# Work moved across the seam between a mixer and a routed expert stage: requests, conversions and the first routing's norm

**Profiler page.** How to read it: one execution, slowest core, us unless ns; L and a number is a source line. 1 busy time by engine, 2 the same in 40 slices (tenths; PEclk the granted TensorE clock), 3 DMA queues, 4 the chain that set the end, 5 groups by cost and what they waited for, 6 DMA issues and landing times.

```text
span 3332.1 us, 45211 instructions; the slowest of 8 cores (3300.0 to 3332.1 us)
## 1 busy us (share of the span) xinstructions
PE 2587.3 (78%) x13117; PEld 1202.5 (36%) x13117; DVE 1988.0 (60%) x5481; ACT 1126.0 (34%) x1793; POOL 70.9 (2%) x118
## 2 busy tenths in 40 slices
PE   8364656572333659999988999997999999899996
PEld 1122222231122324444443444453444444344442
DVE  0223535454988426888855788884678886433223
ACT  0244342532234412244543234444224443311111
POOL 0100000001000000000000000000000000000000
PEclk9687778676655779999999999998999999999998
DMA  9888957649997795567775557677556677666662
GB/s 284 183 112 115 144 113 84 79 120 182 110 155 150 206 179 182 171 203 214 227 220 180 178 167 215 214 228 209 181 168 193 204 226 228 196 191 191 191 191 89
DMA packets 427986, 588.91 MB, mean 177 GB/s; under 512 B 17834, under 2 KB 283722, under 8 KB 419298
## 3 DMA queue, kind: packets, MB, share of 16 engines
q1 hardware_dynamic: 372980, 412.89, 41.7%
q0 software_dynamic: 45552, 106.01, 22.5%
q10 hardware_dynamic: 9216, 67.11, 5.8%
HBM read 580.21 MB, written 156.30 MB: 221 GB/s over the span
## 4 chain that ended last, share of the span: by engine, by line
PE 56%; DVE 16%; DMA 12%; issue 9%; ACT 5%; SPq 1%; DVEq 1%; POOL 0%; ACTq 0%; POOLq 0%
PE pp_psU L1230 21%; PE pp_psV L1244 20%; PE pp_psR L1177 3%; PE pp_psW L1211 3%; PE pp_psP L497 2%; DMA gate_scr<-sb_Wst 2%; PE pp_psG L597 2%; DVE sb_hotB L1525 2%; DVE sb_hotB L1528 2%; PE pp_psP L257 2%; DMA sb_xf<-x_scr 2%; DMA sb_wm<-w_mod 2%; DMA sb_U<-uv_scr 1%; DMA sb_wq<-wq_scr 1%; DMA sb_rg_g<-xp 1%
## 5 line engine op out<-in xcount | busy, mean ns | idle before, releaser
L1230 PE MATMUL pp_psU<-sb_h2T,sb_U 128*128 128x512 bf16 x4096 | 991.0, 386 | 25.2 <-DMA sb_U<-uv_scr 19.6
L1244 PE MATMUL pp_psV<-sb_V,sb_P 128*128 128x512 bf16 x4096 | 978.3, 382 | 29.0 <-DVE sb_acc L1552 15.1
L1340 ACT ACTIVATE sb_gl<-pp_psU 128x512 bf16<-128x512 f32 x512 | 304.6, 597 | 1089.1 <-PE pp_psU L1230 1088.7
L1244 PEld LDWEIGHTS pp_psV<-sb_V,sb_P 128*128 128x128 bf16 x4096 | 399.1, 98 | 502.9 <-issue 51.2
L1230 PEld LDWEIGHTS pp_psU<-sb_h2T,sb_U 128*128 128x128 bf16 x4096 | 399.1, 99 | 488.9 <-issue 56.9
L1552 DVE TENSOR_TENSOR sb_acc<-pp_psV,sb_acc 128x512 f32<-128x512 f32 x480 | 329.4, 686 | 382.9 <-PE pp_psV L1244 380.0
L1327 ACT ACTIVATE sb_Wst<-pp_psW 128x512 bf16<-128x512 f32 x512 | 277.4, 595 | 255.1 <-PE pp_psW L1211 205.1
L1211 PE MATMUL pp_psW<-sb_hotA,sb_hotB 128*128 128x128 bf16 x2048 | 184.5, 239 | 172.3 <-DVE sb_hotB L1528 124.7
L1538 DVE TENSOR_TENSOR sb_P<-sb_gl,sb_Wc 128x1024 bf16<-128x1024 bf16 x256 | 176.1, 688 | 221.5 <-ACT sb_gl L1340 207.3
L1211 PEld LDWEIGHTS pp_psW<-sb_hotA,sb_hotB 128*128 128x128 bf16 x2048 | 148.2, 106 | 248.3 <-issue 216.8
L1525 DVE TENSOR_TENSOR sb_hotB<-sb_iota,sb_ijgT 128x1024 bf16<-128x1024 bf16 x256 | 174.3, 681 | 20.9 <-ACT sb_ijgT L1317 10.5
(11 more groups left out here) (193 smaller groups left out, 2308.7 us busy)
## 6 DMA issues: line engine op xcount, KB each, us to landing
sb_U<-uv_scr SPq DMA_DIRECT2D x512, 256.0 KB, 4.5
sb_V<-uv_scr SPq DMA_DIRECT2D x128, 1024.0 KB, 5.8
gate_scr<-sb_Wst ACTq DMA_DIRECT2D x64, 1024.0 KB, 5.2
sb_Wc<-gate_scr SPq DMA_DIRECT2D x64, 1024.0 KB, 9.3
uv_scr<-peer_ut POOLq DMA_DIRECT2D x16, 2048.0 KB, 44.3
uv_scr<-peer_v POOLq DMA_DIRECT2D x16, 2048.0 KB, 61.8
sb_wm<-w_mod SPq DMA_DIRECT2D x24, 1024.0 KB, 14.9
sb_wq<-wq_scr SPq DMA_DIRECT2D x48, 256.0 KB, 5.5
```

The lines of the kernel that those rows point to most:

```text
L1230: mm = pe.matmul(psU[n % 2][:], lhsT=U[n % 4][:, kc, :], rhs=h2T[g % 2][:, kc, :], start=(kc == 0), stop=(kc == KC - 1))
L1244: mm = pe.matmul(psV[n % 2][:], lhsT=P[ch % 2][:, b, k * 128:(k + 1) * 128], rhs=V[(2 * ch + cols) % 3][:, b, :], start=(b == 0), stop=(b ...
L1340: S.then_inc(act.activation(out=gl[n // 2 % 2][:, n % 2, :], in_=psU[n % 2][:], func=AF.Gelu_apprx_tanh), "gelu", n)
```

**Old kernel.**

| stretch, us | PE busy | DVE busy | ACT busy | granted PE clock | DMA share | GB/s |
|---|---|---|---|---|---|---|
| 700-800 | 43.75 | 45.88 | 16.08 | 0.64 | 0.64 | 194 |
| 800-900 | 42.06 | 92.61 | 23.92 | 0.74 | 1.01 | 110 |
| 900-1000 | 29.25 | 89.61 | 35.38 | 0.50 | 1.03 | 147 |
| 1000-1100 | 37.16 | 91.28 | 44.84 | 0.50 | 0.72 | 153 |
| 1100-1200 | 65.84 | 23.18 | 34.23 | 0.77 | 0.93 | 191 |
| 1200-1300 | 69.89 | 46.96 | 16.50 | 0.85 | 0.78 | 190 |
| 1300-1400 | 100.00 | 79.76 | 28.17 | 1.00 | 0.57 | 175 |
| whole span | 2587.3 | 1988.0 | 1126.0 | 0.876 | | 177 |

**Task.**

```python
def trunk_layer(x, mods, lw, attend, h0_f, h0_b):
    sh1, sc1, ga1, sh2, sc2, ga2 = mods
    h = modulated_norm(x, g_mix, sh1, sc1)
    q, k, v, xr, yg = mixer_inputs(h, w_in, conv_w, conv_b)
    o_att = attend(q, k, v, attn_sink)
    o_rnn, hf, hb = rglru_mixer(xr, yg, ...)
    mix = jnp.concatenate([o_att, o_rnn], axis=-1)
    x = x + ga1 * jnp.einsum('bsm,md->bsd', mix, w_out)
    h2 = modulated_norm(x, g_ffn, sh2, sc2)
    x = x + ga2 * peer(h2, pq, psk, pu, pv)
    return x, k, v, hf, hb
# peer: q = h2 @ w_query; two top-16 of 128 keys per head; top-16 of their sums;
# softmax g; sum over the chosen of 16,384 experts of g * gelu(h2 . u) * v
```

**Modification.**

- The four x1 tiles of group 0 are requested by GpSimd's queue once the latent's last input projection has run, behind the mixer's conversions, into the place of memory that the input weights have left. ScalarE takes their statistics after the latent's front, VectorE normalises them between the latent's front and its output projection; the results lie in the four U buffers until they are transposed.
- The shift, scale and gain rows of that norm are requested in the mixer; only the gate row is left behind it.
- Two more conversions run in each attention; the first routing keeps 8 of 12.
- In the passes the first two query weights are requested 8 instead of 3 blocks ahead; queries, choices and one-hot work start 2 half-blocks later (the choice's spacing a little closer).
- The first expert weights (U) wait for the last transpose of group 0.

```diff
@@ -33,15 +33,15 @@
 LAG = 1
 
 AT_NORM = lambda k: 2 + 6 * k
-AT_QUERY = lambda c: 28 + 4 * c
-
-AT_TOP = lambda k, step: (97, 114, 150, 186)[k] + (step if k == 0 else 2 * step)
-AT_HOT = lambda k, b: (115, 151, 187, 223)[k] + (b * 36 // 16 if k < 3 else b * 19 // 16)
+AT_QUERY = lambda c: 30 + 4 * c
+
+AT_TOP = lambda k, step: (99, 116, 151, 186)[k] + (step if k == 0 else 2 * step)
+AT_HOT = lambda k, b: (117, 152, 187, 223)[k] + (b * 35 // 16 if k < 3 else b * 19 // 16)
 
 AT_FINAL = lambda k: 7 + 4 * k
 
 
-ROUTE_CONV = 12
+ROUTE_CONV = 8
 PASS_CONV = 4
 AT_CONV = lambda i: 30 + 40 * i
 
...
@@ -365,12 +365,17 @@
                 S.wait_ge(pool, *CONV_AT[i])
                 convert(i)
 
+            residual_over(pool, 0, range(TPG))
+            S.wait_ge(pool, "pj", (1, len(units(1)) - 1))
+            for k in range(TPG):
+                load_x1(0, k)
+
 
 
         CONV_AT = []
         for s in range(2):
             CONV_AT += [("gy", (s, 1, 0)), ("qk", (s, ("q", 0, 1))), ("qk", (s, ("q", 0, 4))), ("qk", (s, ("q", 1, 3))), ("kv", (s, 3))]
-            CONV_AT += [("pv", (s, it)) for it in (0, 3, 6)]
+            CONV_AT += [("pv", (s, it)) for it in (0, 2, 4, 6, 8)]
 
...
@@ -407,6 +412,8 @@
                 else:
                     for tl in range(NXT, 8):
                         load_x(1, tl)
+                    S.wait_ge(sp, "xn", (1, 7))
+                    sp_load_mods(0, "B", ga=False)
                     S.wait_ge(sp, "rnn_t")
                     S.then_inc(sp.dma_start(out=rn_d, in_=rnn_t[:]), "o_rn", by=16)
...
@@ -629,6 +636,8 @@
         def act_mixer():
             for s in range(2):
                 act_front(s)
+            for k in range(TPG):
+                act_norm(0, k)
 
         def act_unit(s, x):
...
@@ -751,6 +760,9 @@
             S.then_inc(dve.tensor_scalar(out=hb[:], in0=fvec[:, 20:36], scalar1=0.5, scalar2=None, op0=ALU.mult), "dve_const", "hb")
             for s in range(2):
                 dve_front(s)
+                if s == 1:
+                    for k in range(TPG):
+                        dve_norm(0, k)
                 dve_out(s)
 
         def dve_front(s):
...
@@ -1027,11 +1040,15 @@
 
             return x1t[:] if g else acc[:, k, :]
 
+        def h2b_tile(g, k):
+
+            return h2b[k % 2][:] if g else U[k][:].rearrange("p k e -> p (k e)")
+
 
         def sp_experts():
             mixer_over(sp)
             S.then_inc(sp.dma_start(out=GFb[:], in_=gfin_d.to_broadcast([128, D])), "c_gfb", by=16)
-            sp_load_mods(0, "B")
+            sp_load_mods(0, "B", pro=False)
 
             def load_u(n):
...
@@ -1068,7 +1085,8 @@
             for i in range(4):
                 S.then_inc(sp.dma_start(out=wq0_buf(i), in_=wq16_d[i * 512:(i + 1) * 512, :].rearrange("(j p) x -> p j x", p=128)),
                            "wq0all", i, by=16)
-            wq_at = {AT_QUERY(c) // 2 - 3: c for c in range(16)}
+            wq_at = {AT_QUERY(c) // 2 - (3 if c >= 2 else 8): c for c in range(16)}
+            S.wait_ge(sp, "h2tp", (0, TPG - 1))
             for n in range(3):
                 load_u(n)
             load_w(0)
...
@@ -1103,6 +1121,10 @@
             S.then_inc(sp.dma_start(out=wq[c % 2][:], in_=wq16_d[c * 128:(c + 1) * 128, :].rearrange("p (k e) -> p k e", k=KC)),
                        f"wq{c % 2}", (g, c), by=16)
 
+        def load_x1(g, k):
+            t = g * TPG + k
+            S.then_inc(pool.dma_start(out=x1_tile(g, k), in_=x1_d[t * 128:(t + 1) * 128, :]), f"x1t{k}", g, by=16)
+
 
         def pool_route(g):
             yield 0
...
@@ -1115,12 +1137,12 @@
                 S.then_inc(pool.dma_start(out=Gb[:], in_=row[:, D:2 * D].to_broadcast([128, D])), "m_g2", by=16)
             for k in range(TPG):
                 yield max(0, AT_NORM(k) - 3)
-                t = g * TPG + k
                 if g > 0 and k > 0:
                     S.wait_ge(pool, "h2b", (g, k - 1))
                 elif g > 0:
                     S.wait_ge(pool, "h2b", (g - 1, TPG - 1))
-                S.then_inc(pool.dma_start(out=x1_tile(g, k), in_=x1_d[t * 128:(t + 1) * 128, :]), f"x1t{k}", g, by=16)
+                if g > 0:
+                    load_x1(g, k)
             if g == 0:
                 S.then_inc(pool.dma_start(out=skT[:], in_=skT_d.rearrange("p (a b) -> p a b", a=16)), "c_skT", by=16)
                 S.then_inc(pool.dma_start(out=iota16[:], in_=iota_d.rearrange("p (j x) -> p j x", j=16)), "c_iota", by=16)
...
@@ -1164,7 +1186,7 @@
                 elif g > 0:
                     S.wait_ge(pe, "ijgT", (g - 1, TPG - 1))
                 for kc in range(KC):
-                    tp = pe.transpose(psRb[:, kc * 128:(kc + 1) * 128], h2b[t % 2][:, kc * 128:(kc + 1) * 128], identb[:])
+                    tp = pe.transpose(psRb[:, kc * 128:(kc + 1) * 128], h2b_tile(g, k)[:, kc * 128:(kc + 1) * 128], identb[:])
                 S.then_inc(tp, "h2tp", (g, k))
             S.wait_ge(pe, "c_skT")
 
...
@@ -1250,14 +1272,18 @@
             passes(pe_block, lambda g: [pe_route(g), pe_hot(g)], lambda g: iter(()))
 
 
+        def act_norm(g, k):
+            S.wait_ge(act, f"x1t{k}", g)
+            if g * TPG + k > 0:
+                S.wait_ge(act, "sB_rs", (g, k - 1) if k > 0 else (g - 1, TPG - 1))
+            act_stats(x1_tile(g, k), stB, "sB", (g, k))
+
         def act_route(g):
             for k in range(TPG):
                 yield AT_NORM(k) + 1
-                S.wait_ge(act, f"x1t{k}", g)
-                if g * TPG + k > 0:
-                    S.wait_ge(act, "sB_rs", (g, k - 1) if k > 0 else (g - 1, TPG - 1))
-                act_stats(x1_tile(g, k), stB, "sB", (g, k))
-                yield AT_NORM(k) + 8
+                if g > 0:
+                    act_norm(g, k)
+                yield AT_NORM(k) + 10
                 S.wait_ge(act, "h2tp", (g, k))
                 if g >= 2:
 
...
@@ -1352,31 +1378,35 @@
             passes(act_block, lambda g: [act_route(g), act_hots(g)], act_final)
 
 
+        def dve_norm(g, k):
+            t = g * TPG + k
+            S.wait_ge(dve, "sB_rt", (g, k))
+            S.then_inc(dve.reciprocal(out=stB[2][:], in_=stB[1][:]), "sB_rs", (g, k))
+            if k == 0 and g == 0:
+                dve_load_mods(0, "B")
+                S.wait_ge(dve, "m_sh", ("B", 0))
+                S.wait_ge(dve, "dve_mod", ("B", 0))
+            if k == 0 and g == 2:
+                S.wait_ge(dve, "m_g2")
+                S.wait_ge(dve, "m_sh2")
+                S.then_inc(dve.scalar_tensor_tensor(out=Gb[:], in0=Gb[:], scalar=1.0, in1=gtmp[:], op0=ALU.add, op1=ALU.mult),
+                           "dve_mod", ("B", 1))
+                S.wait_ge(dve, "dve_mod", ("B", 1))
+            S.wait_ge(dve, "sB_rs", (g, k))
+            if t > 0:
+                S.wait_ge(dve, "h2b", (g, k - 1) if k > 0 else (g - 1, TPG - 1))
+            S.then_inc(dve.scalar_tensor_tensor(out=x1_tile(g, k), in0=x1_tile(g, k), scalar=stB[2][:, 0:1], in1=Gb[:], op0=ALU.mult,
+                                                op1=ALU.mult), "h2b", ("gain", g, k))
+            S.wait_ge(dve, "h2b", ("gain", g, k))
+            if g > 0:
+                S.wait_ge(dve, "h2tp", ((t - 2) // TPG, (t - 2) % TPG))
+            S.then_inc(dve.tensor_tensor(out=h2b_tile(g, k), in0=x1_tile(g, k), in1=SHb[:], op=ALU.add), "h2b", (g, k))
+
         def dve_route(g):
             for k in range(TPG):
                 yield AT_NORM(k) + 3
-                t = g * TPG + k
-                S.wait_ge(dve, "sB_rt", (g, k))
-                S.then_inc(dve.reciprocal(out=stB[2][:], in_=stB[1][:]), "sB_rs", (g, k))
-                if k == 0 and g == 0:
-                    dve_load_mods(0, "B")
-                    S.wait_ge(dve, "m_sh", ("B", 0))
-                    S.wait_ge(dve, "dve_mod", ("B", 0))
-                if k == 0 and g == 2:
-                    S.wait_ge(dve, "m_g2")
-                    S.wait_ge(dve, "m_sh2")
-                    S.then_inc(dve.scalar_tensor_tensor(out=Gb[:], in0=Gb[:], scalar=1.0, in1=gtmp[:], op0=ALU.add, op1=ALU.mult),
-                               "dve_mod", ("B", 1))
-                    S.wait_ge(dve, "dve_mod", ("B", 1))
-                S.wait_ge(dve, "sB_rs", (g, k))
-                if t > 0:
-                    S.wait_ge(dve, "h2b", (g, k - 1) if k > 0 else (g - 1, TPG - 1))
-                S.then_inc(dve.scalar_tensor_tensor(out=x1_tile(g, k), in0=x1_tile(g, k), scalar=stB[2][:, 0:1], in1=Gb[:], op0=ALU.mult,
-                                                    op1=ALU.mult), "h2b", ("gain", g, k))
-                S.wait_ge(dve, "h2b", ("gain", g, k))
-                if t >= 2:
-                    S.wait_ge(dve, "h2tp", ((t - 2) // TPG, (t - 2) % TPG))
-                S.then_inc(dve.tensor_tensor(out=h2b[t % 2][:], in0=x1_tile(g, k), in1=SHb[:], op=ALU.add), "h2b", (g, k))
+                if g > 0:
+                    dve_norm(g, k)
             for c in range(16):
 
                 yield AT_QUERY(c) + 5
```

(8 more changed lines are left out.)

**Outcome.** Run time went up by 1.4%.

The changed kernel is slower: its time is 1.0145 times that of the kernel before (95% interval 1.0113 to 1.0176). It took 3379.78, 3381.89 and 3387.59 us, against 3333.12 and 3336.62 us before; a fourth run of it, 3706.11 us, and two runs of before were disturbed and are left out. The profiled execution took 3381.89 us.

The account below looks back on a forecast made before the run. Between output projection and expert passes neither TensorE nor VectorE alone was taken to set the pace. Gains of 13 + 10 - 5 + 20 = 38 us took the profiled 3333 us to 3295 us, range 3245 to 3345 us.

Parts of the forecast that it names:

- the seam: From the mixer's output projection to the first query matmul: norm beside the projection, first query at about 787, gain 13 us.
- The price of the conversions: Four conversions move from the first routing to the attention, DMA engines busy only 0.15 there; 5 us lost in the mixer.
- The earlier query weights: Second group's first two query weights requested earlier: 20 us gained of the 36.79 us wait; the next weights still starved.
- The relief of the first routing: Four conversions leave the first routing, where a gate store held the chain for 19.61 us: 10 us gained.
- The way to a slower kernel that the prediction named: Row loads some 35 us late hold VectorE; second group's wait moves to expert weights: about 3355 us. Over 2% slower: 0.06.

**Why the prediction was wrong.**

It forecast 3295 us from gains at the seam, in the first routing and in the first pass; the kernel took about 3382 us, 1.0145 times the time before.

**Main cause.** Two parts of the change make up the loss. The conversions added to the mixer hold up the rows that the mixer itself needs: with the two of the prompt's attention put back, the latent's attention starts at 598.7 us in the mean over the cores instead of 628.4 us, as it had before (598.2 us). And the steps of the routing, moved by up to two half-blocks, lengthen the first three passes: with the steps alone put back the passes take 2228.2 us instead of 2255.4 us (2230.5 before). With conversions and steps both put back the kernel takes 0.9970 times the time before (0.9943 to 0.9997); with the conversions alone all put back 1.0063, with the steps alone 1.0107, with neither 1.0145. By these times the conversions look like the larger part, but the intervals of the two overlap (1.0041 to 1.0085, 1.0068 to 1.0146), and in the traces the end moves by 22.1 us and 19.7 us.

**The price of the conversions was the step that failed most.** The prediction charged 5 us to the mixer, because one stretch near the end of the latent's attention showed a DMA share of 0.15. In the 60 us ahead of that stretch the share was 0.63 to 0.94, though, and half of the added conversions run in the prompt's attention, where the share was 1.00 and more from 340 to 440 us before the change. Two more conversions lengthened that backlog to about 480 us; the latent's attention starts 30.2 us later in the mean over the cores, not 5. On core 2, 23.5 us later, the wait for the prompt's residual rows rose from 32.57 to 39.40 us and that for a tile of latent rows from 15.18 to 31.73 us. The rows go through SyncE's queue and the conversions through GpSimd's, and yet one holds the other. The Trainium skill, page "DMA: Bandwidth & Descriptors", section "Issuing engines are not separate DMA queues", says that DMAs of the scalar, sync and gpsimd engines run on the same 16 DMA engines and interleave. The traces agree: a share of 1.05 in the 20 us after 440 us on core 2, 0.49 of it GpSimd's queue and 0.56 SyncE's, while the rows of SyncE's queue were waited for. The conversions of the latent's attention cost some 7 us more, at the projection (below).

**The steps were put at nothing, without a reason.** The prediction's sum has no term for the half-block shifts. Measured, they cost 27 us in the passes (2255.4 against 2228.2 us). In the changed kernel 2 us (first pass) and 5 to 7 us (second and third) come at the start of a pass, where the copy of the transposed tile falls behind the output norm's statistic in ScalarE's order (on core 2, 21.8 us into the second pass before, 32.5 us after), and 4 to 5 us net in each around blocks 56 to 80, where VectorE has 79 operations in eight blocks instead of 71. With the transposes and copies alone put back, or the choices and one-hot work alone, each growth goes by itself; the orders behind them are read from the trace of one core.

**The earlier query weights were worth 20 us in the forecast and nothing in the trace.** On core 2 a wait of 36.79 us for query weights and then one of 40.65 us for expert weights became 36.46 us for expert weights and then 40.65 us for query weights: 77.44 us together before, 77.11 us after. TensorE's own idle time for the two was 58.0 us before and 62.0 us after in the mean over the cores. The last four conversions run in that stretch, and the prediction itself named the way in which the wait merely moves; it gave it too little weight. That the conversions set this sum fits the traces, but no run here left them out.

**The seam was right in mechanism.** The norm beside the projection was to cost 5 us and bring the first query 13 us forward. With the conversions as before the projection takes 9 us longer (39.4 against 30.2 us), since VectorE does all four tiles before its first eviction (TensorE waited 6.5 to 6.9 us for that), and the time from the projection's start to the first query falls from 82.2 us to 71.3 us, by 11 us. With five conversions ahead of the x1 tiles in the queue the projection lost 16 us instead of 9. The relief of the first routing, forecast as 10 us, is 6.6 us: 292.4 us in the changed kernel, 299.0 us with all 12 conversions back in it. What is left of the change without the conversions and the steps (the norm, the requests and the earlier weights, 33 us of the forecast) brings the end 3.8 us forward in the mean over the cores.

**The way to a slower kernel that the prediction named came true in part.** It was that the x1 rows land late behind five conversions and hold VectorE ahead of the projection's evictions, that the wait in the first pass merely moves to the expert weights, and that the kernel takes about 3355 us. ScalarE did wait 16.8 us for the first of these rows (core 4), and the wait did move. But these two explain neither the late front nor the longer passes, and so not the 3382 us.

**What to carry to other kernels.**

Background copies cost here where their backlog ended and not where they were requested: look at the DMA share from the request to the next load that something waits for, in every phase that gets more of them, and not in one nearly empty window. In a kernel whose engines work in program order, a shift of a step by one or two places changes which operation stands behind which; list the new neighbours of each moved step and the chain that each of them waits for, before calling a shift neutral. And ask of a request made earlier, in a stretch in which the DMA engines are full, whether it only changes which load is late, as it did here.

**What was not expected of the hardware.**

The two waits of the first pass, for query weights and for expert weights, exchanged their places on the chain and kept their sum to 0.3 us (77.44 and 77.11 us on core 2, one execution each). With the conversions and the steps of the routing put back it was SyncE's own queue that stood still there: 25.38 us in one issue of a query weight, and 46.08 us of waiting for expert weights after it, 71.46 us together.
